# Gate units, pooling and small products reordered in a two-block transformer kernel

## The edit

The three gate units with both tiles (8, 9 and 10) are made in three fp32r passes. The input's high part is copied by ScalarE and its low part made by VectorE; of the six half units, ScalarE rounds four and VectorE two, and VectorE makes all six low parts. The masks of the softplus tile move from GpSimd to VectorE, the four Ln and Exp steps of the two tiles' norm become two, and the embedding's affine step and the first low part of the branch weights change place in VectorE's stream. The small columns are no longer a block of their own: they are issued one by one among the products of unit 2. Pooling is normed tile by tile, its band products run all first-tile ones first, and its product has three passes, for which the pooling weights are split too. The first pair of feature blocks of both MLPs uses another bank and takes its high-part products ahead of those with the low part. Filler products are added before three waits of TensorE and a fourth filler is doubled in number with half the columns. A square root of the pooling norm is taken in halves, and semaphore counts are moved to fit.

```diff
...
+    gxH, gxL = cube(parts("gate_x_hi", "X2", 0, KD * SEQ), KD), cube(parts("gate_x_lo", "params", 0, KD * SEQ), KD)
+    from_conv, from_sb, from_x = [parts(f"gate_hi_{n}", of, c, HALF_U) for n, of, c in (("conv", "arena", 1024), ("sb", "arena", 12 * L), ("x", "xT", 0))]
+    gate_hi = [from_conv, from_sb, from_x, from_conv, from_x, from_conv]
...
-        for what, name in ((SP, "sp_made"), (Z, "w_made")):
-            pool.wait_ge(S(name), 1 if what is SP else 2)
-            a0 = cube(what[:, 0:2048], 8)[:, :, 0:P]
-            a1 = cube(what[:, 2048:3072], 8)
-            nc.gpsimd.tensor_tensor(a0, a0, masks("strict", 8), ALU.mult).then_inc(S("masked"), 1)
-            nc.gpsimd.tensor_tensor(a1, a1, masks("strict", 8), ALU.mult).then_inc(S("masked"), 1)
+        pool.wait_ge(S("w_made"), 2)
+        for a in (Z0[:, :, 0:P], Z1):
+            nc.gpsimd.tensor_tensor(a, a, masks("strict", 8), ALU.mult).then_inc(S("masked"), 1)
...
+                        if u == 2 and p_ > 0 and k % 2 and c < 3:
+                            column = next(between)
+                            if (p_, k, c) == (2, KD - 1, 2):
+                                column.then_inc(S("ba_psum"), 1)
...
-        pe.wait_ge(S("wba_in"), 16)
-        for i, (a, r) in enumerate([xblk(0), xblk(1), (0, META)]):
-            for k in range(KD):
-                last = mm(B[4][0:r, 8 * i:8 * i + 8], xT[:, k, a:a + r], wba[:, k, :], start=(k == 0), stop=(k == KD - 1))
-        last.then_inc(S("ba_psum"), 1)
...
+        keep_going(2, 7, P)
...
-        for u in range(7, 11):
-            tokens(u, [xblk(0), xblk(1)] if u > 7 else [xblk(1)])
+        tokens(7, [xblk(1)])
+        def gate_unit(u):
+            for part in range(2):
+                h = 2 * (u - 8) + part
+                passes = (gxH, gate_hi[h]), (gxL, gate_hi[h]), (gxH, wlo[:, u % SLOTS, part * HALF_U:(part + 1) * HALF_U])
+                name, count = GATE_HI[h]
+                pe.wait_ge(S(name), (2 * len(SPLIT) if name == "split_hi" else 0) + count)
+                for p_, i in [(p_, i) for p_ in range(3) for i in range(NT)] if part == 0 else [(p_, i) for i in range(NT) for p_ in range(3)]:
+                    n = group[0] + i
+                    if part == 0 and p_ == 0:
+                        bank_free(n)
+                    if h == 0 and i == 0:
+                        if p_ == 0:
+                            pe.wait_ge(S("xT_act"), XT_HI)
+                        if p_ == 1:
+                            pe.wait_ge(S("xT_dve"), 6)
+                    if p_ == 2 and i == 0:
+                        pe.wait_ge(S("split_lo"), 2 * len(SPLIT) + h + 1)
+                    x_, w_ = passes[p_]
+                    for kk in range(4):
+                        last = mm(B[n % 4], x_[:, 4 * part + kk, i * P:(i + 1) * P], w_[:, kk * 512:(kk + 1) * 512], start=(part == 0 and p_ == 0 and kk == 0), stop=(part == 1 and p_ == 2 and kk == 3))
+                    if part == 1 and p_ == 2:
+                        last.then_inc(S("proj"), 1)
+                if part == 0:
+                    last.then_inc(S("half_used"), 1)
+            group[0] += NT
+        for u in (8, 9, 10):
+            gate_unit(u)
...
+        keep_going(2)
...
+        keep_going(2, 3)
...
-                    keep_going(22, 5, P)
+                    keep_going(44, 5, P // 2)
...
+            def first_pair(w_hi, w_lo):
+                feature = lambda w_, k, c: w_[:, k * 512 + c * P:k * 512 + (c + 1) * P]
+                for k in range(KD):
+                    if k % 2 == 0:
+                        pe.wait_ge(S("xT_hi"), 4 * (m + 1) + k // 2 + 1)
+                    for c in range(2):
+                        for w_ in (w_hi, w_lo):
+                            mm(B[0][:, c * SEQ:(c + 1) * SEQ], feature(w_, k, c), xTH[:, k, 0:SEQ], start=(k == 0 and c == 0 and w_ is w_hi), stop=False)
+                for k in range(KD):
+                    if k % 2 == 0:
+                        pe.wait_ge(S("xT_split"), 4 * (m + 1) + k // 2 + 1)
+                    for c in range(2):
+                        last = mm(B[0][:, c * SEQ:(c + 1) * SEQ], feature(w_hi, k, c), xTL[:, k, 0:SEQ], start=False, stop=(k == KD - 1 and c == 1))
+                last.then_inc(S("up"), 1)
             def up(q, j, jj=0, wait=True):
                 w_hi, w_lo = ready(q, jj)
-                for pr in range(2):
+                if q == 0:
+                    first_pair(w_hi, w_lo)
+                for pr in range(1 if q == 0 else 0, 2):
...
-        for c in range(0, KD, 2):
+            return mm(B[4 + c // 2][:, at + P:at + SEQ], X1[:, 1, c * P:(c + 1) * P], bands[:, c // 2, 1, :], start=False, stop=(c % 2 == 1))
+        def pooled(n, g, k, x_, w_, first=False, final=False):
+            i, f = n // 2, 2 * g + k
+            return mm(B[n][:, (g % 2) * FF:(g % 2 + 1) * FF], x_[:, f, i * P:(i + 1) * P], w_[:, f * FF:(f + 1) * FF], start=first, stop=final)
+        for c in range(KD):
             from_first(c)
         pe.wait_ge(S("pool_in"), 2)
-        for c in range(0, KD, 2):
-            from_second(c)
-            from_first(c + 1)
-            from_second(c + 1).then_inc(S("four_psum"), 1)
-        pe.wait_ge(S("pool_weights"), 1)
+        for c in range(KD):
+            last = from_second(c)
+            if c % 2:
+                last.then_inc(S("four_psum"), 1)
+        pool_lo = wlo[:, U_POOL % SLOTS, 0:KD * FF]
+        for g in range(4):
+            pe.wait_ge(S("pool_weights"), 3 + g // 2)
+            pe.wait_ge(S("turned_act"), 12 + g + 1)
+            for n in (g // 2, 2 + g // 2):
+                for k in range(2):
+                    pooled(n, g, k, xTH, pool_hi, first=(g % 2 == 0 and k == 0))
+                    pooled(n, g, k, xTH, pool_lo)
         for n in range(4):
-            i = n // 2
             for g in (2 * (n % 2), 2 * (n % 2) + 1):
-                turned(g)
+                pe.wait_ge(S("turned_dve"), 8 + g + 1)
                 for k in range(2):
-                    last = mm(B[n][:, (g % 2) * FF:(g % 2 + 1) * FF], xT[:, 2 * g + k, i * P:(i + 1) * P], slab(U_POOL, 2 * g + k, FF), start=(k == 0), stop=(k == 1))
...
+                    last = pooled(n, g, k, xTL, pool_hi, final=(g % 2 == 1 and k == 1))
...
+        act(gxH, xT[:, :, META:L], ACT.Copy).then_inc(S("xT_act"), 1)
...
+        def gate_round(h):
+            u, half = 8 + h // 2, slice((h % 2) * HALF_U, (h % 2 + 1) * HALF_U)
+            landed(sc, u)
+            act(gate_hi[h], slot(u)[:, half], ACT.Copy).then_inc(S("split_hi"), 1)
+        gate_round(0)
         for g in range(4):
             sc.wait_ge(S("z_psum"), g + 7)
             act(ZM[:, 2 * g:2 * g + 2, :], cube(B[(7, 0, 1, 2)[g]][0:META, :], 2), ACT.Copy).then_inc(S("zm_out"), 1)
+        gate_round(1)
...
-            root(4, ssq[:, 4 * i:4 * i + 4], rsd[:, 4 * i:4 * i + 4], 1.0 / 128, C("eps6")).then_inc(S("o_rstd"), 1)
-        sc.wait_ge(S("z_out"), 4)
+        line(act(rsd, ssq, ACT.Ln, scale=1.0 / 128, bias=C("eps6")))
+        act(rsd, rsd, ACT.Exp, scale=-0.5).then_inc(S("o_rstd"), 1)
+        sc.wait_ge(S("zm_out"), 4)
+        Zm, SPm = Z[0:META, 3072:5120], SP[0:META, 3072:5120]
+        line(act(SPm, Zm, ACT.Abs))
+        line(act(SPm, SPm, ACT.Exp, scale=-1.0))
         sc.wait_ge(S("z_out"), 6)
         sc.wait_ge(S("o_normed"), 2)
-        sc.wait_ge(S("zm_out"), 4)
-        for f, kw in ((ACT.Abs, {}), (ACT.Exp, {"scale": -1.0}), (ACT.Ln, {"bias": None})):
-            src, srm = (Z[:, 0:3072], Z[0:META, 3072:5120]) if f is ACT.Abs else (SP[:, 0:3072], SP[0:META, 3072:5120])
-            kb = {"bias": C("one")} if "bias" in kw else kw
-            km = {"bias": C("one", META)} if "bias" in kw else kw
-            line(act(SP[:, 0:3072], src, f, **kb))
-            if f is ACT.Ln:
-                act(SP[0:META, 3072:5120], srm, f, **km).then_inc(S("sp_ln"), 1)
-            else:
-                line(act(SP[0:META, 3072:5120], srm, f, **km))
+        line(act(SP[:, 0:3072], Z[:, 0:3072], ACT.Abs))
+        line(act(SP[:, 0:3072], SP[:, 0:3072], ACT.Exp, scale=-1.0))
+        act(SP[:, 0:3072], SP[:, 0:3072], ACT.Ln, bias=C("one")).then_inc(S("sp_ln"), 1)
+        act(SPm, SPm, ACT.Ln, bias=C("one", META)).then_inc(S("sp_ln"), 1)
...
+        def gate_low(h):
+            u, half = 8 + h // 2, slice((h % 2) * HALF_U, (h % 2 + 1) * HALF_U)
+            name, count = GATE_HI[h]
+            dve.wait_ge(S(name), (2 * len(SPLIT) if name == "split_hi" else 0) + count)
+            tt(wlo[:, u % SLOTS, half], slot(u)[:, half], f32(gate_hi[h]), ALU.subtract).then_inc(S("split_lo"), 1)
+        def gate_both(h):
+            u, half = 8 + h // 2, slice((h % 2) * HALF_U, (h % 2 + 1) * HALF_U)
+            landed(dve, u)
+            nc.vector.tensor_copy(gate_hi[h], slot(u)[:, half]).then_inc(S("gate_hi"), 1)
+            gate_low(h)
+        def gate(n):
+            u, i = n // 2, n % 2
+            cols = slice((u % 2) * 512, (u % 2 + 1) * 512)
```

(165 more changed lines are left out.)

35 lines of the change are left out of this document (19 added, 16 removed).

## The program it belongs to

```python
h = layer_norm(concat([meta, x]), ln_emb_g, ln_emb_b)
proj = h @ w_in                      # columns: dn_qkv, dn_z, dn_b, dn_a, sb_qkv, gates
dn_b, dn_a                           # 4 + 4 columns of the projection
z = einsum(q, k) * scale; mask = key < query
log_keep = where(mask, log_sigmoid(-z), 0)      # -softplus(z), masked
later = cumsum(log_keep, reverse) - log_keep
o_dn = rms_norm(o_dn, dn_norm_g) * silu(dn_z)
gate = sigmoid(gates.reshape(b, l, 2, d) + b_gate)
merged = gate[:, :, 0] * (o_dn @ w_branch_dn) + gate[:, :, 1] * (o_sb @ w_branch_sb)
mix = merged @ w_out
# second block
xn = rms_norm(x, norm_mix[1])
pooled[g] = trailing_mean(xn_g, (2, 4, 8, 16)[g]) - xn_g      # 4 groups of 256 columns
x = x + einsum("bsgc,gcd->bsgd", pooled, pool_w) * pool_scale
x = x + (relu(rms_norm(x, norm_mlp) @ w_up) ** 2) @ w_down    # w_up 1024x4096, in both layers
```

## Baseline

| what | value |
| --- | --- |
| median of 3 runs | 1045.51 us |
| lowest, highest | 1044.99 us, 1045.7 us |
| the profiled execution, its time | 1053.11 us |
| the profiled execution, its span | 1050.9 us |
| granted TensorE clock, mean over the span | 0.965 |
| TensorE matmul busy | 978.8 us, 93% |
| VectorE busy | 526.3 us, 50% |
| ScalarE busy | 386.0 us, 37% |
| GpSimd busy | 33.6 us, 3% |
| chain of work that ended last | PE 81%, DMA 9%, DVE 5%, ACT 2% |

### Its profile

One profiled execution on the slowest core, in us unless ns is written; L12 is line 12 of the kernel. 1 busy time (PEld: TensorE's weight loads), 2 busy tenths in 40 slices (PEclk: granted clock), 3 DMA queues, 4 the chain that ended last, 5 costly groups with the idle time before them and its releaser, 6 DMA issues.

```text
span 1050.9 us, 14628 instructions
## 1 busy us (share of the span) xinstructions
PE 978.8 (93%) x6233; PEld 756.5 (72%) x6233; DVE 526.3 (50%) x808; ACT 386.0 (37%) x490; POOL 33.6 (3%) x51
## 2 busy tenths in 40 slices
PE   8999989999899998757889999999999989999997
PEld 7998776445776533213438888999999879999995
DVE  5893463186554102001039568455645755546554
ACT  4554302953442101001046455334334344344341
POOL 1400100011000000000000000000000000000000
PEclk9999999998999998888989999999999989999999
DMA  9733420432867999999996540645545434546421
GB/s 332 238 118 123 153 90 1 156 140 88 338 254 311 409 394 423 422 420 422 419 397 245 196 161 1 237 164 183 217 160 198 162 141 146 194 165 224 171 80 40
DMA packets 67272, 229.40 MB, mean 218 GB/s; under 512 B 4096, under 2 KB 5408, under 8 KB 54544
## 3 DMA queue, kind: packets, MB, share of 16 engines
q1 hardware_dynamic: 65360, 223.28, 56.0%
q0 software_dynamic: 1632, 5.26, 1.5%
q10 hardware_dynamic: 224, 0.07, 0.0%
HBM read 227.54 MB, written 1.05 MB: 218 GB/s over the span
## 4 chain that ended last, share of the span: by engine, by line
PE 81%; DMA 9%; DVE 5%; ACT 2%; issue 1%; SPq 1%; DVEq 0%; ACTq 0%
PE bank L1376 17%; PE bank L1387 16%; PE bank L1112 6%; PE bank L695 5%; PE bank L719 5%; DMA ring<-in_expert_w_up 4%; PE bank L1256 4%; DMA arena<-in_expert_w_up 3%; PE bank L708 3%; PE bank L986 2%; PE bank L1025 2%; PE bank L1318 2%; DMA X_xT<-in_expert_w_up 2%; PE bank L1260 2%; PE bank L1077 1%
## 5 line engine op out<-in xcount | busy, mean ns | idle before, releaser
L2383 DVE TENSOR_TENSOR w_lo<-ring,w_hi 128x2048 fp32r<-128x2048 f32 x76 | 170.6, 2288 | 87.7 <-ACT w_hi L1706 87.6
L1706 ACT ACTIVATE w_hi<-ring 128x2048 fp32r<-128x2048 f32 x76 | 141.2, 1910 | 92.8 <-PE bank L1387 86.9
L1376 PE MATMUL bank<-xT_hi,w_hi 128*128 128x256 f32 x512 | 143.8, 281 | 2.6 <-DVE xT_lo L2371 2.6
L1376 PE MATMUL bank<-xT_hi,w_lo 128*128 128x256 f32 x512 | 143.6, 280 | 0.0
L1376 PE MATMUL bank<-xT_lo,w_hi 128*128 128x256 f32 x512 | 143.2, 280 | 0.0
L1387 PE MATMUL bank<-w_hi,hidden_lo 128*128 128x512 f32 x256 | 99.9, 390 | 0.0
L1387 PE MATMUL bank<-w_lo,hidden_hi 128*128 128x512 f32 x256 | 99.8, 390 | 0.0
L1387 PE MATMUL bank<-w_hi,hidden_hi 128*128 128x512 f32 x256 | 99.6, 389 | 0.0
L1376 PEld LDWEIGHTS bank<-xT_hi,w_hi 128*128 128x128 f32 x512 | 96.1, 188 | 3.5 <-issue 3.0
L1376 PEld LDWEIGHTS bank<-xT_lo,w_hi 128*128 128x128 f32 x512 | 96.4, 188 | 0.5
L1376 PEld LDWEIGHTS bank<-xT_hi,w_lo 128*128 128x128 f32 x512 | 95.9, 187 | 0.0
(11 more groups left out here) (539 smaller groups left out, 1714.7 us busy)
## 6 DMA issues: line engine op xcount, KB each, us to landing
ring<-in_mlp_w_up SPq DMA_DIRECT2D x32, 1024.0 KB, 7.3
ring<-in_mlp_w_down SPq DMA_DIRECT2D x32, 1024.0 KB, 6.3
ring<-in_w_in SPq DMA_DIRECT2D x22, 1024.0 KB, 7.6
ring<-in_expert_w_down SPq DMA_DIRECT2D x20, 1024.0 KB, 12.8
arena<-in_expert_w_gate SPq DMA_DIRECT2D x14, 1024.0 KB, 13.4
arena<-in_expert_w_up SPq DMA_DIRECT2D x14, 1024.0 KB, 15.5
ring<-in_expert_w_gate SPq DMA_DIRECT2D x13, 1024.0 KB, 13.7
ring<-in_expert_w_up SPq DMA_DIRECT2D x13, 1024.0 KB, 15.8
```

Source lines behind the costliest of these rows:

```text
L1376: last = mm(B[4 + (2 * j + pr) % 4][:, cc * SEQ:(cc + 1) * SEQ], w_[:, k * 512 + c * P:k * 512 + (c + 1) * P], x_[:, k, 0:SEQ], start=(k = ...
L1706: act(whi[:, n % 2, half], slot(u)[:, half], ACT.Copy).then_inc(S("split_hi"), 1)
L2383: tt(wlo[:, u % SLOTS, half], slot(u)[:, half], f32(whi[:, n % 2, half]), ALU.subtract).then_inc(S("split_lo"), 1)
```

## A guess before measuring

TensorE was taken to bound the stretches changed. Gate units 4 to 5 us, pooling 6, MLPs 2, small columns perhaps 2 and fillers about nothing summed to 14 us, giving 1032 us, range 1025 to 1040 us.

## Timing with the edit

The kernel now needs 1.5% less time.

| | before | changed |
| --- | --- | --- |
| median of 4 runs | 1045.25 us | 1029.64 us |
| lowest to highest | 1044.99 to 1045.7 us | 1028.04 to 1031.62 us |
| ratio, 95% interval | | 0.9851, [0.9822, 0.988] |
| span of the profiled execution | 1050.9 us | 1027.9 us |
| its time and mean granted clock | 1053.11 us, 0.965 | 1029.7 us, 0.979 |

The change gains 15.6 us. The two profiles differ by 23.0 us, as the profiled execution of before was a long one: 27 other executions of that kernel, timed beside the experiments, took 1040.83 to 1050.94 us, and their time follows the mean clock (0.979 at 1040.83, 0.968 at 1050.94). So stretches are compared at the same granted clock where that can be done.

A forecast was written before the change was run, and what follows sets the result against it.

The forecast's parts named there:

- TensorE's own saving in the gate units: Gate units: 48 of 56 f32 products go to three passes, 41.4 us becoming about 34, gaining 7 us for TensorE alone.
- VectorE should hold TensorE for a few microseconds: Gate units: VectorE, busy 22.95 us, gets some 20 us more and nearly becomes the bound, leaving 4 to 5 us gain.
- The low half that was feared: Gate units: the last unit's low half, after softplus and masks in VectorE's stream, should hold TensorE a few microseconds.
- The masks, counted only as load: Gate units: two masks are among VectorE's added work of some 20 us in all; no gain was claimed for them.
- Pooling, said to be 6 us: Around pooling: first-tile band products start at once, subtractions leave the path, the three-pass product costs about the same; 6 us.
- MLPs starting on high parts: Start of both MLPs: beginning on high parts hides the low part, 0.89 us each time, 2 us in the sum.
- Small columns dealt among wide ones: Small-column products: dealing them among wide products gives perhaps 2 us.
- Fillers cost or give about nothing: Added filler products in TensorE's stream: claimed to cost or give about nothing.

## Review

### Why the prediction came true, and which of its steps did not

The time, 1029.64 us, lies 2.4 us below the 1032 us predicted and within 1025 to 1040. The main cause of the gain is less TensorE time in the gate units. The three-pass gate units alone, with the masks on VectorE and the new streams around them, made the kernel before 7.2 us faster (ratio 0.9931 [0.9906, 0.9957]). The stretch from the first gate product to the first reversed sum fell from 49.1 to 40.9 us, with a granted clock of 1.00 in both. The second cause is the pooling part: alone it gave 4.6 us (ratio 0.9956 [0.993, 0.9981]). The earlier start of both MLPs adds 1.2 us each by the trace. Together that is 14.2 us, and the fillers take back 1 to 3 us (below), so the parts account for 11 to 13 of the 15.6 us. The rest is within the intervals, some 2.7 us either way for each part, and no run explains it. At the same mean clock, 0.979, two executions took 1040.8 and 1043.1 us before and two took 1029.7 and 1031.6 us changed, so 9 to 13 us come without a change of the mean clock; the rest goes along with that clock, whose mean was mostly 0.970 to 0.979 before and 0.979 to 0.982 after.

- **TensorE's own saving in the gate units, said to be 7 us: right.** 48 f32 products of 0.863 us (41.4 us) became 144 of 0.229 us (33.0 us): 8.4 us. The prediction took 0.237 us a pass from a branch of 48 products in 11.37 us, whose first and last ones took longer than the rest (0.231 us each in the middle). The Trainium skill, in "FP8 and Floating Point Precision", section TensorE Precision Notes, says that a true FP32 product makes four passes through the array. By an estimate from that, three passes would save a quarter; the trace agrees in the main: an f32 product cost 0.863 / 0.229 = 3.8 passes, and three passes saved a fifth.
- **"VectorE should hold TensorE for a few microseconds", so only 4 to 5 us of gain: this step failed.** It put VectorE's load at 23 us and some 20 us more, so about 43 us, which is above the 41 us that TensorE needs. VectorE was busy for 39.2 us in a stretch of 41.0, and not one wait of TensorE for it followed. Two things explain the 4 us: the first low half was made ahead of the stretch (2.28 us, from 180.84 us), and the four affine steps took 4.9 us instead of 7.4 us, as GpSimd's masks no longer ran beside them. The low half that was feared came 0.7 us before its first product. The stretch gained 8.2 us and the kernel 7.2 us, so the term was 2 to 4 us too small.
- **The masks, counted only as load.** Moving them paid a little: with the masks back on GpSimd the stretch took 42.2 instead of 40.9 us, since the two masks took 10.17 us there and 2.36 us on VectorE, and TensorE waited 1.21 us. The median moved by 2.2 us, to 1031.84 us, and the ratio by 1.0 us, with intervals that overlap, so in the time the effect is not shown.
- **Pooling, said to be 6 us through the early start of the band products and the two subtractions off the path: right in the order, but a part of the cause was not named.** The stretch fell from between 21.0 and 22.3 us to 15.8 us with the pooling part alone, and the time by 4.6 us. The band products also ran at half pace before, with a granted clock of 0.69 in the stretch from 843.10 to 854.00 us after TensorE had idled 2.76 us; they took 8.3 us, and 5.5 us at full clock. With three fillers in that wait and nothing else the stretch was 19.4 us, so 1.6 to 2.9 us are the clock's, and 3.6 us come from the order and from the pooling product. That product was said to cost about what it did in f32; it took 5.9 us instead of 7.07 us. The time of the kernel with the three fillers did not move (ratio 1.0003 [0.9977, 1.0029]), so how much of the clock's part reaches the end is not settled.
- **MLPs starting on high parts, 0.89 us each: right and a little small.** From the turning of the tiles to the first down product it took 26.2 us before and 25.0 us after in the first MLP, and the same 1.2 us less in the second. This was read from the trace and not tried alone.
- **Small columns dealt among wide ones, "perhaps 2 us": wrong.** The term had no row behind it. With the block put back the changed kernel took 1029.43 us, no different from 1029.64 us. A small f32 product took 0.17 us in the block (4.11 / 24) and 0.22 us or more dealt out; nothing of it hides. What the dealing costs is about made up by the clock, which fell behind the block (0.50 from 60 to 64 us) and not behind the dealt columns (1.00).
- **"Fillers cost or give about nothing": wrong for one.** Without the added fillers the kernel took 1026.81 us, and the mean clock was the same. The filler of twice the number and half the columns took 9.93 us instead of 5.07 us and kept TensorE from weights that were there 2.5 us earlier. By the trace the following stage starts 3.9 us late, 1.7 us of it from a lower clock in the products between, whose cause is open. The time says 1.1 us (by the ratios) to 2.8 us (by the medians), within its interval.

That the sum came out so near was partly luck. The gate units gave 2 to 4 us more than their term. The small columns and fillers together gave 3 to 5 us less than theirs, and pooling 1.4 us less in the time.

### What to carry to other kernels

A product in plain f32 costs more than three passes of split fp32r (0.863 against 0.69 us here), and the difference is gained as long as other engines can make the parts in the time that TensorE needs. Look for the last half that is made, and the time between its end and its first use, before fearing a busy engine. When TensorE idles ahead of small products, price the products behind the gap at both clocks, as the gap's length isn't all that it costs. A filler must be shorter than the shortest wait that it stands in; here halving its columns didn't halve it.

### What the runs showed of the hardware

- **The time of a small f32 product hardly followed its columns.** 44 instructions of 128 columns took 5.07 us and 88 of 64 columns took 9.93 us, 0.115 and 0.113 us each. With 8 columns it was 0.09 us each in a block (4.11 / 48) and 0.11 us dealt out.
- **GpSimd and VectorE slow each other, and which one pays varies.** In the kernel before, VectorE's affine steps beside GpSimd's masks took 2.0 and 2.9 us instead of 1.22 us, and the two masks took 4.93 us. Two masks of the same size later in that kernel, with VectorE mostly idle, took 2.00 us each. With the masks beside VectorE's w_lo subtractions in the changed kernel the subtractions took 2.27 and 2.43 us and the masks 10.17 us. The Trainium skill, in "SBUF — State Buffer", section Who interferes with whom, says that a VectorE instruction with two SBUF inputs contends with a GpSimd instruction that reads SBUF, and that the order of issue decides who is blocked. The two runs agree that both engines can lose; no run here tests the order of issue.
- **The clock fell behind a row of tiny products.** After the block of small columns the granted clock was 0.50 to 0.69 from 60 to 64 us in five profiles, without any idle time of TensorE; with the columns dealt out it was 1.00 in three. The weights' transfers from memory ran at that time in the first case and not in the second (DMA share 0.96 to 1.05 against 0.00), and no run here parts the two.
- **Small products with 16 output rows between wide ones with 128 cost more**, 0.34 us against 0.22 us for small ones with 128 rows. The Trainium skill, in "TensorEngine Tiling (Array Packing)", section Key Properties, says that changing the tiling mode drains TensorE. No run here separates that from other reasons.
